# The output gate's matmuls in the attention levels of a hybrid diffusion step: one product behind each chunk in place of eight pieces behind the steps

## The chip, the cores and the metric

The kernel runs on one core of a Trainium2 chip. The metric is the device time of one execution in microseconds (us). Everything is computed in float32.

## The reference, cut to what matters

One layer of a diffusion backbone is applied to 512 sample tokens and 128 context tokens (640 in all, D_MODEL 1024). After RMSNorm and an adaptive modulation, one projection `h @ w_in` feeds two mixers that run side by side: an S5 state-space model, and HGRN2, a gated linear recurrence with 4 heads of 128 channels. Both are projected back, merged by gates, projected and added to x; a top-2 mixture of 16 experts and a last RMSNorm follow. The change touches the HGRN2 part:

```python
shift1, scale1, gate1, shift2, scale2, gate2 = adaln(cvec, w_ada, b_ada)   # silu(c) @ w_ada + b_ada
u, q_in, f_fwd, f_bwd, i_in, g_out, gate_s5, gate_hg = jnp.split(h @ w_in, IN_SPLITS, axis=-1)
...
att = jnp.einsum('bhtd,bhsd,bhtsd->bhts', qb, kb, decay)       # decay: exp of differences of cumulated log gates
o = jnp.einsum('bhts,bhsv->bhtv', att, vb) + jnp.einsum('bhtd,bhdv->bhtv', qb * jnp.exp(bcum), S)
...
o = o.reshape(bsz, L, HG_WIDTH) * norm_w.astype(f32) * jax.nn.silu(g_out.astype(f32))
```

`g_out` is the output gate: 512 columns of `h @ w_in`, needed only when the outputs `o` are ready.

## The kernel before, in words

The program is written engine by engine, and semaphores tie the engines together; the order in each engine's block is the order of execution. The 640 tokens are five chunks of 128. Weights come from DRAM as a stream of tiles of 1024 x 128 into a ring of six slots (`weight_ring`). SyncE issues tile t (L443) once `tile_used` shows that tile t - 6 was given back; TensorE gives tiles back by an increment that rides on a later matmul (`free_tiles`, `first`).

The HGRN2 attention matrices `att` are built without dividing by small decays: for each of two directions, seven levels split every chunk into halves of 64, 32, ... 1 tokens. The 14 pairs of direction and level are the steps (`STEPS`, L405). A step goes as follows.

- VectorE (from L1165): subtracts cumulated log gates in two halves into `exp_tmp` (L1176 and L1179 forward, L1177 and L1180 backward); takes the five products of the step before out of PSUM (`take_nodes`, L1157, a predicated copy into `att`); waits for the exponential; multiplies keys and queries with it in two halves into `node_x` (L1187, L1188) and signals `node_ready`.
- ScalarE (from L719): one exponential over `exp_tmp` (L708) a step, and behind it now and then the copy of a finished product out of PSUM (L616).
- TensorE (from L1681): waits for `node_ready`, and for each of the five chunks multiplies `node_x` with itself, four heads into one PSUM bank (L1689). The two banks 6 and 7 alternate, and `dve_bank` holds chunk c until VectorE has copied chunk c - 2.

TensorE has more to do than that, and fills in work behind the five chunks of steps 0 to 11, in four rounds i = s // 3 of three steps. In the first step of a round, `ada` (L1471) computes up to four tiles of the second modulation, `silu(c) @ w_ada`. In the second and the third, `half_project` (L1456) computes half the tokens (a = 0, then a = 1; 320 tokens, eight matmuls over the contraction) of one 128-column tile of the output gate `g_out`. The second step also ends with `select` (L1482), tiny matmuls that turn the rows of `ada` into columns; VectorE adds the bias to them (`vectors`, L975) before the next step's subtractions. ScalarE takes the rows of `ada` in steps with n % 3 == 1, and the finished gate tile in steps with n % 3 == 0 one round later:

```python
exp_in_place(3 + n)
if n % 3 == 1 and n < 12:
    ...
    take_rows(raw3_job(i), ada_rows, end_tiles(i))
elif n % 3 == 0 and n > 0:
    take(g_job(n // 3 - 1), halves(g_hg[:, n // 3 - 1, :]), ACT.Copy)
```

These products use three pairs of banks, 0 to 5, in turn; `act_bank` waits until ScalarE has taken the job three before. The tiles of round i are `T_FILL + 5 i` and up: first those of `ada`, then one of the gate. Behind step 13 TensorE starts the merge gates (`gate(0)`) and then the outputs (`outputs`, L1500 and L1503).

A matmul of float32 shows as two records in the profile: one chunk is 4 matmuls or 8 records, one product of the gate is 1 matmul or 2 records, a half of a gate tile is 16 records.

Of the kernel before, what the change touches and what calls it, by code (L numbers as in the profile page):

```python
# [32 lines left out]
KD = D // P  # L33
# [3 lines left out]
HALF = TOK // 2  # L37
CH = TOK // P
# [27 lines left out]
T_ADA1, T_U, T_Q, T_FF, T_FB, T_V, T_ADA2, T_GLU, T_FILL, T_MERGE = 0, 16, 20, 24, 28, 32, 36, 54, 56, 74  # L66
TILES = T_MERGE + 3 * KD
RING = 6
# [3 lines left out]
GRP = 4  # L72
# [18 lines left out]
def hybrid_step(nc, x_t, x_rows, pos_rows, small, const, masks, stream, w_out, norm_f, hg_state, router_w,  # L91
                w_gate, w_up, w_down, y_rows, s5_new, hg_new):
    ctx = ExitStack()
    with ctx:
# [41 lines left out]
        h_t = put("h_t", [P, KD, TOK])  # L136
        ring0 = top[0]
        ring = put("weight_ring", [P, RING, KD, P])
# [93 lines left out]
        def pair(job):  # L232

            n = job % 3
            return ps[:, 2 * n:2 * n + 2, 0:HALF]
# [44 lines left out]
        for_act = sem("for_act")  # L280
# [66 lines left out]
        n = 0  # L347
# [6 lines left out]
        n = 0  # L354
# [54 lines left out]
        def raw3_job(i):  # L409

            return A["fill"] + 2 * i

        def g_job(i):
            return A["fill"] + 2 * i + 1
# [8 lines left out]
        def end_tiles(i):  # L423
            return min(GRP, ADA_END - GRP * i)
# [984 lines left out]
        def _(pe):  # L1409
            mm = nc.tensor.matmul  # L1410

            def act_bank(job):

                if job >= 3:
                    pe.wait_ge(act_took, job - 2)
# [7 lines left out]
            def free_tiles(n=1):  # L1423

                owed[0] += n

            def first(ins):
                if owed[0]:
                    ins.then_inc(tile_used, owed[0])
                    owed[0] = 0  # L1430

            def tile(t):
                pe.wait_ge(tile_in[t % RING], 16 * (t // RING + 1))
                return ring[:, t % RING, :, :]
# [16 lines left out]
            def half_project(job, t, a, used=1):  # L1451

                act_bank(job)
                w = tile(t)
                for k in range(KD):
                    last = mm(pair(job)[:, a, :], w[:, k, :], h_t[:, k, a * HALF:(a + 1) * HALF], start=(k == 0),  # L1456
                              stop=(k == KD - 1))
                    if k == 0:
                        first(last)
                if a == 1:  # L1460
                    last.then_inc(for_act, 1)
                    free_tiles(used)

            def ada(job, t0, count):

                act_bank(job)
                for j in range(count):
                    w = tile(t0 + j)
                    for k in range(KD):
                        rows = slice(32 * (k % 4), 32 * (k % 4) + 32)  # L1470
                        last = mm(pair_flat(job)[rows, 0, j * P:(j + 1) * P], csil[:, k, :], w[:, k, :],  # L1471
                                  start=(k < 4), stop=(k >= 4))
                        if k == 0:
                            first(last)
                    free_tiles()
                last.then_inc(for_act, 1)
# [43 lines left out]
            for k in range(KD):  # L1520
                for a in range(2):
                    last = mm(pair(A["ss1"])[:, a, :], ones, x_sq[:, k, a * HALF:(a + 1) * HALF], start=(k == 0),
                              stop=(k == KD - 1))
# [5 lines left out]
            for i in range(4):  # L1529
                last = select(V["ada1"], RAW1[i], ada_rows1[i], GRP * i, GRP)  # L1530
# [6 lines left out]
            for n in range(8):  # L1537
# [4 lines left out]
                for i in range(8):  # L1542
                    last = nc.tensor.transpose(pair_flat(job)[:, i // 4, (i % 4) * P:(i % 4) * P + P],
                                               gpre[d][:, ri, 8 * half + i, :, :].rearrange("p s c -> p (s c)"), ident)
# [4 lines left out]
            for n in range(8):  # L1549
# [3 lines left out]
                for i in range(8):  # L1553
                    pr = 8 * half + i
                    for g2 in range(2):
                        last = mm(pair(job)[g2 * STATE:(g2 + 1) * STATE, i // 4, (i % 4) * NB:(i % 4 + 1) * NB],  # L1556
                                  gt[:, d, ri, pr, g2 * STATE:(g2 + 1) * STATE], uf[:, 2 * pr + g2, :], start=True,
                                  stop=True)
# [4 lines left out]
            for n in range(4):  # L1563
# [3 lines left out]
                for jj in range(2):  # L1567
                    j = 4 * (n // 2) + 2 * jj + g2
                    rows = slice(g2 * STATE, (g2 + 1) * STATE)
                    for d in range(2):  # L1570
                        for r in range(4):
                            pr = 4 * (j // 2) + r
                            for ri in range(2):
                                last = mm(bank(job)[32 * r:32 * r + 32, (2 * jj + d) * P:(2 * jj + d + 1) * P],
                                          bbar[rows, ri, d, pr * GC:pr * GC + 32],
                                          m_lhs[rows, d, ri, pr, d:d + BLK, :].rearrange("p t c -> p (t c)"),
                                          start=(ri == 0), stop=(ri == 1))
# [9 lines left out]
            for c in range(CH):  # L1587
                job = A["v"] + c
                act_bank(job)
                for m in range(4):  # L1590
                    for k in range(KD):
                        last = mm(pair_flat(job)[:, 0, m * P:(m + 1) * P], h_t[:, k, c * P:(c + 1) * P],  # L1592
                                  ring[:, slots[m], k, :], start=(k == 0), stop=(k == KD - 1))
# [9 lines left out]
            for n in range(4):  # L1603
                job = A["y"] + n
                act_bank(job)
                for i in range(4):
                    for g2 in range(2):
                        last = mm(pair(job)[:, g2, i * NB:(i + 1) * NB], wt[:, i, 2 * n + g2, :],
                                  uf[:, 2 * (4 * n + i) + g2, :], start=(i == 0), stop=False, skip_group_check=True)
                        if i == 0 and g2 == 0:  # L1610
                            first(last)
                for i in range(4):
                    pr = 4 * n + i
                    for ri in range(2):
                        for d in range(2):
                            col = d * 32 + ri * PAIRS + pr
                            for lo, hi in ((0, NB),) if d == 0 else ((0, SB), (SB, NB)):
                                for g2 in range(2):
# [6 lines left out]
                                    else:  # L1625
                                        rhs = xh[rows, NB - 1:SB - 1:-1, col]
                                    last = mm(pair(job)[:, g2, i * NB + lo:i * NB + hi], lhs, rhs, start=False,  # L1627
                                              stop=(i == 3 and ri == 1 and lo > 0), skip_group_check=True)
                last.then_inc(for_act, 1)
            dve_bank(V["ada2"])  # L1630
            for i in range(5):
                ada(A["ada2"] + i, T_ADA2 + GRP * i, min(GRP, ADA_MID - GRP * i))
                if i >= 1:
                    last = select(V["ada2"], A["ada2"] + i - 1, ada_rows2[i - 1], GRP * (i - 1), GRP)
# [5 lines left out]
            for m in range(4):  # L1640
# [3 lines left out]
                for k in range(4):  # L1644
                    for a in range(2):
                        last = mm(pair(job)[:, a, :], w[:, 4 * (m % 2) + k, :], g_t[:, k, a * HALF:(a + 1) * HALF],  # L1646
                                  start=(k == 0), stop=(k == 3))
# [5 lines left out]
            for d in range(2):  # L1653
                pe.wait_ge(kd_ready, d + 1)
                for c in range(CH):
                    job = A["kt"] + d * CH + c
                    act_bank(job)
                    for h in range(HEADS):
                        last = nc.tensor.transpose(pair_flat(job)[:, 0, h * P:(h + 1) * P],
                                                   node_x[d][:, h, c * P:(c + 1) * P], ident)  # L1660
# [4 lines left out]
                for n, c in enumerate((0, 1, 2, SCH) if d == 0 else (3, 2, 1, SCH)):  # L1665
                    job = V["kv"] + 4 * d + n
                    dve_bank(job)
                    for h in range(HEADS):
                        last = mm(bank(job)[:, h * P:(h + 1) * P], kd_t[:, c, h, :], v[:, c, h * P:(h + 1) * P],
                                  start=True, stop=True)  # L1670
# [10 lines left out]
            for s in range(len(STEPS)):  # L1681
                pe.wait_ge(node_ready, s + 1)
                x = node_x[s % 2]
                for c in range(CH):
                    job = node_job(s, c)
                    dve_bank(job)
                    for h in range(HEADS):
                        both = x[:, h, c * P:(c + 1) * P]
                        last = mm(bank(job)[:, h * P:(h + 1) * P], both, both, start=True, stop=True)  # L1689
                        if c == 0 and h == 0:  # L1690
                            first(last)
                    last.then_inc(for_dve, 1)
                i = s // 3
                if i < 4:
                    tiles = T_FILL + (GRP + 1) * i
                    if s % 3 == 0:
                        ada(raw3_job(i), tiles, end_tiles(i))
                    else:
                        half_project(g_job(i), tiles + end_tiles(i), s % 3 - 1)
                    if s % 3 == 1:  # L1700
                        dve_bank(end_job(i))
                        select(end_job(i), raw3_job(i), ada_rows, 0, end_tiles(i)).then_inc(for_dve, 1)
# [297 lines left out]
```

## Time and profile before

| what | us |
|---|---|
| runs shown (3): median | 1643.74 |
| lowest and highest | 1624.27, 1645.22 |
| the profiled execution | 1636.57 |
| its span, first to last instruction | 1634.8 |
| TensorE matmul busy in the span | 1454.9 (89%) |
| VectorE busy | 521.1 (32%) |
| ScalarE busy | 296.0 (18%) |
| a tile of `weight_ring`, issue to landing, median | 5.5 |

The rows below are from the profiled execution. "x" and a number is the count of instructions in a row. PE is TensorE's matmuls, PEld its weight loads, DVE VectorE, ACT ScalarE, SPq SyncE's queue. PEclk is the share of full clock that was granted to TensorE.

### The profile page before, as it was taken

To read this page: it belongs to the slowest core of one execution; us is meant where nothing else is said; L and a number is where in the kernel's file an instruction comes from. 1 tells how busy PE (TensorE), PEld (TensorE's weight loads), DVE (VectorE), ACT (ScalarE), POOL (GpSimd) and SP (SyncE) were. 2 spreads that over 40 slices of the span, in tenths; PEclk is the share of its full clock that TensorE was granted. 3 is DMA by queue.
4 is the path that set the end of the run, shared out by engine and by line. 5 is a ranking of instruction groups with operands and counts; after the bars stand their busy time and mean duration, and the time that the engine had idled before them with its cause. 6 is when DMAs were issued, how large, how long until landed. Compare 5 with 4: busy or idle time off the path is not lost.

```text
span 1634.8 us, 46409 instructions
## 1 busy us (share of the span) xinstructions
PE 1454.9 (89%) x20350; PEld 1097.7 (67%) x20351; DVE 521.1 (32%) x1101; ACT 296.0 (18%) x511; POOL 107.3 (7%) x167
## 2 busy tenths in 40 slices
PE   4999899876888899999994599999999999999994
PEld 3677689745777776667443477786777767668662
DVE  4824880266777532111245111010101101001014
ACT  2314001232222340000011011111111111111112
POOL 0060120100000000000000100000000000000002
PEclk9999899677999999999996799999999999999997
DMA  9278241440231002214117893592593999999975
GB/s 361 77 222 294 60 85 53 164 157 28 68 114 39 26 1 77 77 39 180 39 38 294 300 389 134 189 394 99 218 401 135 396 351 395 343 393 354 345 294 197
DMA packets 87335, 319.72 MB, mean 196 GB/s; under 512 B 11088, under 2 KB 11344, under 8 KB 87024
## 3 DMA queue, kind: packets, MB, share of 16 engines
q1 hardware_dynamic: 72288, 270.05, 43.2%
q0 software_dynamic: 12592, 41.00, 8.2%
q10 hardware_dynamic: 2400, 7.87, 1.8%
q8 instruction: 43, 0.70, 0.2%
q14 instruction: 12, 0.10, 0.0%
HBM read 283.72 MB, written 33.06 MB: 194 GB/s over the span
## 4 chain that ended last, share of the span: by engine, by line
PE 71%; DVE 10%; DMA 10%; SPq 4%; issue 2%; ACT 2%; POOL 1%; POOLq 0%; DVEq 0%; ACTq 0%
PE ps L1839 20%; PE ps L1456 10%; PE ps L1826 9%; DMA expert_w<-in_w_down 7%; PE ps L1444 7%; PE ps L1744 4%; PE ps L1780 4%; SPq L488 4%; PE ps L1689 3%; PE ps L1592 2%; DMA weight_ring<-in_stream 2%; PE ps L1627 2%; PE ps L1646 1%; PE ps L1809 1%; PE ps L1556 1%
## 5 line engine op out<-in xcount | busy, mean ns | idle before, releaser
L1839 PEld LDWEIGHTS ps<-x_block_t,expert_w 128*64 128x64 f32 x14336 | 427.8, 139 | 40.0 <-issue 35.2
L1839 PE MATMUL ps<-x_block_t,expert_w 128*64 128x64 f32 x14336 | 432.2, 223 | 18.9 <-DMA expert_w<-in_w_up 10.4
L1826 PE MATMUL ps<-expert_w,act_t 128*64 128x512 f32 x896 | 209.2, 598 | 4.3 <-DMA expert_w<-in_w_down 4.0
L1389 DVE TENSOR_TENSOR act_t<-silu_tmp,ps 128x64 f32<-128x64 f32 x224 | 49.6, 221 | 401.7 <-ACT silu_tmp L826 401.7
L1456 PE MATMUL ps<-h_t,weight_ring 128*128 128x320 f32 x640 | 176.7, 432 | 0.0
L1456 PEld LDWEIGHTS ps<-h_t,weight_ring 128*128 128x128 f32 x640 | 120.7, 190 | 52.6 <-issue 5.7
L1444 PE MATMUL ps<-h_t,weight_ring 128*128 128x320 f32 x512 | 143.3, 443 | 3.6 <-ACT h_t L637 3.6
L1826 PEld LDWEIGHTS ps<-expert_w,act_t 128*64 128x64 f32 x896 | 58.0, 136 | 109.6 <-issue 107.3
L1444 PEld LDWEIGHTS ps<-h_t,weight_ring 128*128 128x128 f32 x512 | 99.7, 196 | 46.2 <-issue 7.3
L826 ACT ACTIVATE silu_tmp<-ps 128x64 f32<-128x64 f32 x224 | 50.2, 224 | 414.5 <-PE ps L1839 414.5
L1689 PE MATMUL ps<-node_x 128*128 128x128 f32 x560 | 74.1, 291 | 30.2 <-DVE att L1157 16.0
L1689 PEld LDWEIGHTS ps<-node_x 128*128 128x128 f32 x560 | 69.5, 203 | 35.0 <-DVE att L1157 18.5
L1393 DVE COPY y_block<-ps 128x512 f32<-128x512 f32 x28 | 19.4, 692 | 213.7 <-PE ps L1826 213.7
L588 POOL DMA_DIRECT2D y_sorted<-y_block x56 | 29.6, 529 | 655.6 <-DVE y_block L1393 630.9
L1780 PE MATMUL ps<-w_out_sb,merged 128*128 128x512 f32 x160 | 69.3, 593 | 1.7 <-DVE merged L1251 1.7
L1471 PE MATMUL ps<-weight_ring,c_silu 128*32 128x128 f32 x768 | 37.7, 352 | 30.0 <-DMA weight_ring<-in_stream 29.8
L1780 PEld LDWEIGHTS ps<-w_out_sb,merged 128*128 128x128 f32 x160 | 30.2, 190 | 39.0 <-issue 39.0
L708 ACT ACTIVATE exp_tmp<-exp_tmp 128x2560 f32<-128x2560 f32 x16 | 37.4, 2337 | 86.6 <-DVE exp_tmp L1179 47.7
L1471 PEld LDWEIGHTS ps<-weight_ring,c_silu 128*32 128x32 f32 x768 | 25.6, 137 | 39.5 <-DMA weight_ring<-in_stream 24.2
L813 ACT ACTIVATE x_block_t<-ps 128x512 f32<-128x512 f32 x29 | 17.3, 597 | 179.2 <-PE ps L1809 179.2
L1157 DVE COPY_PREDICATED att<-masks,ps 128x256 f32<-128x256 uint8 x70 | 35.0, 523 | 27.9 <-PE ps L1689 27.9
L575 POOL DMA_INDIRECT x_sorted<-h,router_ints x10 | 11.0, 1105 | 499.5 <-DVE router_ints L1358 496.8
(321 smaller groups left out, 1325.4 us busy)
## 6 DMA issues: line engine op xcount, KB each, us to landing
expert_w<-in_w_gate SPq DMA_DIRECT2D x128, 512.0 KB, 9.7
expert_w<-in_w_up SPq DMA_DIRECT2D x128, 512.0 KB, 11.5
expert_w<-in_w_down SPq DMA_DIRECT2D x128, 512.0 KB, 15.2
weight_ring<-in_stream SPq DMA_DIRECT2D x98, 512.0 KB, 5.5
x_sorted<-zero POOLq DMA_DIRECT2D x18, 512.0 KB, 18.3
x_block<-x_sorted ACTq DMA_DIRECT2D x30, 256.0 KB, 6.4
y_sorted<-y_block POOLq DMA_DIRECT2D x56, 128.0 KB, 5.5
y_sorted<-zero POOLq DMA_DIRECT2D x9, 512.0 KB, 29.4
```

Of the source, the lines that this page charges most:

```text
L488: sp.dma_start(w_slot[3 * f + 2][:, :, :], w_down[bass.ds(e, 1), f, :, :, :] .rearrange("a p k c -> p (a k) c")).then_inc(dn_in[f], 16)
L708: nc.scalar.activation(ex[:, :, :], ex[:, :, :], ACT.Exp).then_inc(e_exp, 1)
L826: nc.scalar.activation(silu[:, f % 2, :], ps[:, f % 2, 0:MB], ACT.Silu).then_inc(silu_ready, 1)
L1389: vec.tensor_tensor(act_t[:, f, :], silu[:, f % 2, :], ps[:, 2 + f % 2, 0:MB], ALU.mult)\
L1444: last = mm(pair(job)[:, a, :], w[:, k, :], h_t[:, k, a * HALF:(a + 1) * HALF], start=(k == 0), stop=(k == KD - 1))
L1456: last = mm(pair(job)[:, a, :], w[:, k, :], h_t[:, k, a * HALF:(a + 1) * HALF], start=(k == 0), stop=(k == KD - 1))
L1471: last = mm(pair_flat(job)[rows, 0, j * P:(j + 1) * P], csil[:, k, :], w[:, k, :], start=(k < 4), stop=(k >= 4))
L1689: last = mm(bank(job)[:, h * P:(h + 1) * P], both, both, start=True, stop=True)
L1744: last = mm(bank(job)[:, 0:HALF], br[:, 4 * w + k, :], y[:, k, a * HALF:(a + 1) * HALF], start=(k == 0), stop=(k == 3))
L1780: last = mm(bank(job), merged[:, k, c * P:(c + 1) * P], wo[:, k, 512 * half:512 * half + 512], start=(k == 0), stop=(k == KD - 1))
L1826: last = mm(ps[MB * half:MB * half + MB, 4, :], act_t[:, f, :], w_slot[3 * f + 2][:, 4 * half:4 * half + 4, :].rearrange("p k c -> p (k c) ...
L1839: last = mm(ps[cols, 2 * w + f % 2, 0:MB], w_slot[3 * f + w][:, k, cols], x_blk_t[:, k, :], start=(k == 0), stop=(k == KD - 1))
```

## The change

The eight `half_project` pieces go, and a function `gate_product(n)` takes their place: product n (0 to 63) is one matmul of tile i = n // 16, token half a = n // 8 % 2, contraction block k = n % 8. One is issued behind each chunk of the steps, as long as n = 5 s + c is below 64. The wait for the tile and for the banks stands at the first product of a tile, the signal to ScalarE and the tile's return at its sixteenth. The order inside a tile, its ring slot and its banks are the same as before. So the gate tile of round i is used from chunk n = 16 i on, ahead of the `ada` tiles of the same round, and is finished in steps 3, 6, 9 and 12 (chunks 0, 1, 2 and 3). `ada` and `select` stay where they were. VectorE's, ScalarE's, GpSimd's and SyncE's programs are not changed.

```diff
+            def gate_product(n):
+
+                i, a, k = n // 16, n // 8 % 2, n % 8
+                t = T_FILL + (GRP + 1) * i + end_tiles(i)
+                if n % 16 == 0:
+                    act_bank(g_job(i))
+                    tile(t)
+                last = mm(pair(g_job(i))[:, a, :], ring[:, t % RING, k, :], h_t[:, k, a * HALF:(a + 1) * HALF],
+                          start=(k == 0), stop=(k == KD - 1))
+                if k == 0:
+                    first(last)
+                if n % 16 == 15:
+                    last.then_inc(for_act, 1)
+                    free_tiles()
...
                     last.then_inc(for_dve, 1)
+                    if CH * s + c < 64:
+                        gate_product(CH * s + c)
                 i = s // 3
                 if i < 4:
-                    tiles = T_FILL + (GRP + 1) * i
                     if s % 3 == 0:
-                        ada(raw3_job(i), tiles, end_tiles(i))
-                    else:
-                        half_project(g_job(i), tiles + end_tiles(i), s % 3 - 1)
+                        ada(raw3_job(i), T_FILL + (GRP + 1) * i, end_tiles(i))
                     if s % 3 == 1:
                         dve_bank(end_job(i))
                         select(end_job(i), raw3_job(i), ada_rows, 0, end_tiles(i)).then_inc(for_dve, 1)
```

## Rows read from the trace of the kernel before

**Rows 1.** The core: span in us, mean granted clock.
```profile
core 0: 1634.8 us, clock 0.944
```

**Rows 2.** Windows: length, then busy us (instructions) of each engine, PEclk, DMA share, GB/s.
```profile
398.00:562.00 164.00, 132.96 (x1012) 115.28 (x1012) 123.47 (x139) 45.13 (x26) 0.00 (x0) 0.95 0.18 60
562.00:700.00 138.00, 137.56 (x553) 96.67 (x554) 34.09 (x67) 29.18 (x35) 0.00 (x0) 1.00 0.14 50
```

**Rows 3.** Timeline, VectorE in step 0: start, duration, what, [idle before, releaser].
```profile
407.03 1.49 DVE L1187 TENSOR_TENSOR node_x<-k_fwd,exp_tmp 128x1280 f32<-128x1280 f32 x1
...
412.77 0.77 DVE L1157 COPY_PREDICATED att<-masks,ps 128x256 f32<-128x256 uint8 x2
414.45 0.45 DVE L1157 COPY_PREDICATED att<-masks,ps 128x256 f32<-128x256 uint8 x1 [0.91 <-PE ps L1689]
...
416.24 0.45 DVE L1157 COPY_PREDICATED att<-masks,ps 128x256 f32<-128x256 uint8 x1 [0.45 <-PE ps L1689]
416.59 1.48 DVE L1187 TENSOR_TENSOR node_x<-k_fwd,exp_tmp 128x1280 f32<-128x1280 f32 x1
```

**Rows 4.** Timeline, TensorE in step 1 (matmuls, one row of weight loads).
```profile
419.52 1.86 PEld L1689 LDWEIGHTS ps<-node_x 128*128 128x128 f32 x16 [1.70 <-DVE node_x L1188]
419.52 2.05 PE L1689 MATMUL ps<-node_x 128*128 128x128 f32 x16 [1.43 <-DVE node_x L1188]
422.80 2.94 PE L1689 MATMUL ps<-node_x 128*128 128x128 f32 x24 [1.23 <-DVE att L1157]
425.58 4.47 PE L1456 MATMUL ps<-h_t,weight_ring 128*128 128x320 f32 x16
429.89 0.95 PE L1482 MATMUL ps<-constants,ada_rows 128*128 128x2 f32 x8
```

**Rows 5.** Timeline, VectorE and ScalarE in steps 2 and 3.
```profile
426.12 1.48 DVE L1187 TENSOR_TENSOR node_x<-k_fwd,exp_tmp 128x1280 f32<-128x1280 f32 x1
430.94 0.17 DVE L975 TENSOR_TENSOR mod<-ps,small_params 128x8 f32<-128x8 f32 x1 [1.94 <-PE ps L1482]
437.76 1.49 DVE L1187 TENSOR_TENSOR node_x<-k_fwd,exp_tmp 128x1280 f32<-128x1280 f32 x1
...
441.73 0.70 ACT L616 ACTIVATE g_out<-ps 128x640 f32<-128x640 f32 x1 [5.32 <-PE ps L1456]
443.61 2.34 ACT L708 ACTIVATE exp_tmp<-exp_tmp 128x2560 f32<-128x2560 f32 x1 [1.17 <-DVE exp_tmp L1179]
```

**Rows 6.** Timeline, other steps: TensorE before steps 0, 5, 13; VectorE.
```profile
409.98 2.05 PE L1689 MATMUL ps<-node_x 128*128 128x128 f32 x16 [3.78 <-DVE node_x L1188]
...
456.82 1.49 DVE L1187 TENSOR_TENSOR node_x<-k_fwd,exp_tmp 128x1280 f32<-128x1280 f32 x1
465.43 4.57 PE L1689 MATMUL ps<-node_x 128*128 128x128 f32 x24 [2.00 <-DVE att L1157]
470.57 1.52 DVE L1187 TENSOR_TENSOR node_x<-k_fwd,exp_tmp 128x1280 f32<-128x1280 f32 x1
...
521.12 1.49 DVE L1187 TENSOR_TENSOR node_x<-q,exp_tmp 128x1280 f32<-128x1280 f32 x1
532.30 1.49 DVE L1187 TENSOR_TENSOR node_x<-q,exp_tmp 128x1280 f32<-128x1280 f32 x1
538.04 1.30 DVE L1157 COPY_PREDICATED att<-masks,ps 128x256 f32<-128x256 uint8 x2
542.52 1.52 DVE L1187 TENSOR_TENSOR node_x<-q,exp_tmp 128x1280 f32<-128x1280 f32 x1
545.48 7.58 PE L1689 MATMUL ps<-node_x 128*128 128x128 f32 x40 [3.53 <-DVE node_x L1188]
```

**Rows 7.** Timeline of SyncE's queue: the tiles of the ring.
```profile
353.79 0.33 SPq L443 DMA_DIRECT2D weight_ring<-in_stream  x1
...
417.15 3.36 SPq L443 DMA_DIRECT2D weight_ring<-in_stream  x4
```

**Rows 8.** Window inside step 5 (columns as in rows 2).
```profile
466.20:469.50 3.30, 3.30 (x18) 3.30 (x17) 1.45 (x2) 0.91 (x1) 0.00 (x0) 0.50 0.02 5
```

## The prediction

> **What bounds the kernel now.** I read the core's span and the windows by stage first: one core, 1634.8 us [rows 1]; in the 164 us of the attention levels TensorE is busy 132.96 us at a mean granted clock of 0.95, VectorE 123.47 us. Neither is full, so a chain between the two sets the pace there. Behind it, from 562 us, TensorE is busy 137.56 of 138 us [rows 2], so a delay of the levels goes through to the end uncut. Then the timeline of the levels. I count a step s from M, the start of its first multiplication (L1187). VectorE multiplies twice, subtracts twice for step s+1, then copies the five chunks of step s out of PSUM. In step 0 M is 407.03, copies 0 and 1 run together from 412.77, copy 2 has waited 0.91 us for TensorE, the last copy starts at 416.24, and M of step 1 is 416.59: 9.56 us later [rows 3]. TensorE shows why the copies wait: in step 1 chunks 0 and 1 start at 419.52 (M + 2.93), and chunk 2 only at 422.80 (M + 6.21), after 1.23 us of idle, since two banks alternate and it needs copy 0 out of the way. Three chunks then run to 425.58, 0.93 us each by these starts, 0.90 by the copies behind them (from 414.45 to 416.24 are two) [rows 3, 4]. So the path of a plain step is multiplications, subtractions, copy 0, chunks 2 to 4, last copy: 9.53 us (416.59 to 426.12). The eight gate products of steps 1 and 2 stand behind chunk 4, mostly under VectorE's work. But in steps 1, 4, 7 and 10 the small select matmuls run behind them, here at 429.89; VectorE needs their result (its addition L975 at 430.94) before it subtracts, and M goes from 426.12 to 437.76, 11.64 us: 2.11 over a plain step [rows 4, 5].
>
> **The change, part by part.** 64 products, so far eight pieces of eight, become one behind each of the first 64 chunks: five in each of steps 0 to 11, four in step 12. Matmuls, weights and bytes stay the same. A piece takes from 425.58 to 429.89, 4.31 us, so a product is 0.54 us [rows 4].
>
> Products 0 and 1 of a step: with them chunks 0 and 1 end at M + 2.93 + 2 x 0.90 + 2 x 0.54 = M + 5.81, and chunk 2 can't start before M + 6.21. They fill the 1.23 us of idle and cost nothing; with that cover gone, 1.08 us a step. Products 2 and 3 stand between chunks 2, 3 and 4, on the path: 1.08 us. Product 4 ends at M + 6.21 + 3 x 1.44 = M + 10.53, and TensorE isn't wanted before about M + 13.5: free. Steps 0 to 12: 13 x 1.08 = +14.0 us. The trace has no product between two chunks. From below it could cost 0 (if product and chunk overlapped), from above 0.70, with the 0.16 us by which a piece's last result comes later than its last issue (4.47 against 4.31). Groups follow each other without a gap in rows 4, so I take 0.54; for the pair in all steps the ends are 0 and +18.
>
> The select: it now ends at M + 10.5 + 0.8, before VectorE's next multiplications do. Of the 2.11 us only VectorE's own 0.17 and a hand-over stay, 0.2: 1.9 saved in each of three steps. The last select has half the matmuls and M goes from 521.12 to 532.30, 11.18 us [rows 6]: 1.45. Together -7.15 us. Bounds: -8 and, if the products push the select past M + 13.5 at the lower clock, -4.
>
> The ada tiles (steps 0, 3, 6, 9) keep their place, now behind product 4: under 2 us of TensorE, ending near M + 12.3, before M + 13.5. Nothing; under a lower clock up to 1 us each.
>
> ScalarE copies a finished group (0.70 us, from 441.73, 0.2 behind TensorE's last issue) ahead of an exponential (2.34 us, from 443.61) [rows 5]. The four groups of sixteen ended at the end of steps 2, 5, 8 and 11; now they end at chunk 0 of step 3, chunk 1 of 6, chunk 2 of 9 and chunk 3 of 12. Queued behind the copy on ScalarE is the exponential for which VectorE's next multiplications wait; its input is ready at M + 5.85. Step 3: group at M + 4.4, nothing. Step 6: M + 5.8, copy until 6.7, exponential until 9.1, still ahead of the last copy. Step 9: M + 6.21 + 1.44 = 7.65, then 0.2, 0.70 and 2.37: 10.92, against 10.61 by the copies: +0.3. Step 12: copies of the two finest levels are slower (two take 1.30 us, not 0.77) [rows 3, 6], chunk 2 starts at M + 6.5, the group ends at M + 9.4, the exponential at M + 12.7, against 10.22 + 1.08 = 11.3 (M was 532.30, then 542.52): +1.4. Together +1.7 us, between 0 (the exponential proves covered) and 4 (steps 6 and 9 at a lower clock).
>
> Weights: the first group's tile is wanted at about 411 us in place of 425. SyncE issued it at 353.79. The next group's is the last of four issued from 417.15 on, and would be wanted from 442 us [rows 7]. Tiles are given back up to one step later, on SyncE's queue and nothing else. Cost 0; from above one landing, 5.5 us, for each of four groups.
>
> At unchanged clock: 14.0 - 7.15 + 1.7 = +8.6 us.
>
> **The clock.** In the levels the granted clock is 0.50, the 1.2 GHz level, in two places: 466.2 to 469.5 [rows 8], where the chunks at 465.43 came after 2.00 us of idle, and step 13, after 3.53 us of idle, whose five chunks take 7.58 us in place of 4.5 [rows 6]. Before 409.98 an idle of 3.78 us passed without a fall that cost anything [rows 6]. So two of three gaps of 2 us or more cost the clock, and 1.43 us (before 419.52 [rows 4]) did not. Their price: the step from 456.82 to 470.57 took 13.75 us, against 11.64 + 0.6 for slower copies: 1.5; step 13: 3.1. The change closes the gap in mid-step (1.23 to 0.40 us) and opens a larger one at its end: from M + 10.5 to M + 13.5, 3.0 us in steps 2, 5, 8, 11; 2.2 us behind the select; 1.2 us behind ada tiles; some 5 us ahead of step 13, which stays slow. Eight gaps of 2.2 to 3.0 us, two of three: five falls at 1.5 us, 7.5, against the one of before: +6 us. From below none, -1.5; from above eight at 3.1, +23.
>
> The Trainium skill (TensorE: Matmul & The Clock Gate, "What's actually happening") says that the lower rate is the default and that recent activity of the array releases it. The rows bear it out so far as both falls come after idle time. By that rule alone the same matmuls spread more evenly should help the clock and not hurt it, which would make the clock's term -1.5 or less in place of +6.
>
> **Sum.** 8.6 + 6 = +14.6 us on the profiled execution, whose time is 1636.57 (span 1634.8): 1651. The median of the runs shown, 1643.74, lies 7.2 above that execution and the fastest 12.3 below it; the forecast stands on the execution, the range allows for both.
>
> **The rivals.** A, the clock holds: for it, 3.78 us once passed unpunished and each busy stretch gets longer; against it, 2.00 us sufficed once. 8.6 - 1.5 = +7, or +4 if step 13 keeps its clock too: 1641 to 1644.
>
> B, it ends faster than before, because products 2 and 3 hide. The place is the stretch from chunk 2 to the last copy. If chunks were bound by their weight loads (1.86 us of loads in a pair that takes 2.05 [rows 4]), a product's 320 columns could stream under the loads of the next chunk. It decides when the path's term falls under 7.15 - 1.7 = 5.45 us, that is when 0.66 of each 1.08 us hides. Full hiding: 1636.6 - 5.45 = 1631. Against it: the piece behind chunk 4 saved nothing, its eight products took 4.31 us.
>
> C, the clock stays low for longer: at the lower level TensorE works without a pause, the group's end, ScalarE's copy and the exponential slip too, and each of eight gaps costs what step 13 does: 8.6 + 23 = +32, 1668. For it: once low, step 13 never recovered within its five chunks. Against: at 466.2 us the fall lasted for less than one step.
>
> D, it doesn't do what it says: products wait for a tile, and TensorE stands in mid-step. For it only that the ring's order must hold; against it the rows of SyncE. Four landings of 5.5 us on top of the forecast: +37, 1673.
>
> **How the numbers follow.** Forecast (+9 to +20) 0.62; A 0.20; B 0.07; C 0.08; D 0.03. The predicted time is the first's, 1651. The range, 1636 to 1665, holds A and the forecast at either end, the median's distance of 7 above, and parts of B and C. 2% (33 us) is about what a measurement of this kernel can tell from no change. Slower by more needs D or C at its worst, 0.04; faster would need more than all stalls that the change touches, 0.01; within, 0.95.
>
> **What would show each step.** Plain steps of 10.6 us from L1187 to L1187 where they were 9.53; 10.8 where they were 11.64; the wait of L975 gone; 0.4 us of idle before chunk 2; ScalarE waiting for a group in steps 9 and 12 and the exponential behind it late; about 3 us of idle ahead of chunk 0 in steps 3, 6, 9, 12 and more low stretches of the clock. Wrong would be plain steps of 9.5 us (B), many steps above 13 us (C), idle in front of products (D). If steps at full clock don't sum to 7 to 10 us more, my path is wrong, whatever the total says.

## The result, and the profile after

| | before | changed |
|---|---|---|
| median of 32 runs each | 1640.08 | 1653.93 |
| lowest to highest | 1621.02 to 1648.78 | 1635.42 to 1665.35 |
| ratio, 95% interval | | 1.0074 [1.0051, 1.0098] |
| the profiled execution | 1636.57 | 1654.22 |
| its span | 1634.8 | 1652.5 |

The change makes the kernel slower: by 13.9 us by the medians, by 0.7%, some 12 us, by the ratio. The ratios, here and with the experiments, leave out executions over 1.5% above the fastest of their kernel, the medians hold all of them. Forecast were 14.6 us and a time of 1651.

In the changed kernel the line of the chunks' matmuls is L1704 (it was L1689), that of the gate products L1471, of `select` L1497, of `ada` L1486. First the kernel before, from step 0's first multiplication to step 13's last copy. Then the changed kernel: the windows of the levels and of the stage behind them, to be held against [rows 2], and again the stretch from step 0's first multiplication to step 13's last copy:

```profile
407.03:553.83 146.80, 117.45 (x944) 102.61 (x945) 111.12 (x128) 37.72 (x22) 0.00 (x0) 0.97 0.19 65
```

```profile
398.00:577.00 179.00, 140.20 (x1012) 119.20 (x1012) 125.64 (x143) 41.93 (x24) 2.04 (x3) 0.90 0.17 57
580.00:718.00 138.00, 137.66 (x553) 96.70 (x554) 34.01 (x66) 29.08 (x35) 0.00 (x0) 1.00 0.15 50
...
410.00:571.00 161.00, 126.75 (x941) 108.28 (x942) 111.42 (x129) 37.38 (x22) 0.00 (x0) 0.89 0.17 59
```

The stage behind is the same to 0.1 us (137.66 against 137.56 us busy), and from the last copy to the end of the span it is 1081.5 us (from 570.99) where it was 1081.7 (from 553.10), so what the levels lose arrives at the end. The granted clock in the levels fell from 0.95 to 0.90, from the first multiplication to the last copy from 0.97 to 0.89.

The intervals from one step's L1187 to the next, in us, read off the timeline of VectorE of each profile:

| step | 0 | 1 | 2 | 3 | 4 | 5 | 6 | 7 | 8 | 9 | 10 | 11 | 12 | sum |
|---|---|---|---|---|---|---|---|---|---|---|---|---|---|---|
| before | 9.56 | 9.53 | 11.64 | 9.53 | 9.53 | 13.75 | 10.26 | 9.57 | 11.65 | 9.54 | 9.53 | 11.18 | 10.22 | 135.5 |
| changed | 13.17 | 10.61 | 11.57 | 10.61 | 10.60 | 12.04 | 11.12 | 10.64 | 11.86 | 11.90 | 11.87 | 11.66 | 12.63 | 150.3 |

So 14.8 of the 17.7 us between the two spans arise there. Step 0 begins at 407.03 before and at 410.12 after the change, although nothing ahead of it was edited: those 3.1 us are not the change's.

TensorE in steps 1 and 2 of the changed kernel (timeline; start, duration, what, and in brackets the idle time ahead):

```profile
426.23 1.16 PE L1704 MATMUL ps<-node_x 128*128 128x128 f32 x8 [0.89 <-DVE node_x L1188]
427.22 0.70 PE L1471 MATMUL ps<-h_t,weight_ring 128*128 128x320 f32 x2
427.76 1.05 PE L1704 MATMUL ps<-node_x 128*128 128x128 f32 x8
428.65 0.70 PE L1471 MATMUL ps<-h_t,weight_ring 128*128 128x320 f32 x2
429.51 1.16 PE L1704 MATMUL ps<-node_x 128*128 128x128 f32 x8
430.50 0.70 PE L1471 MATMUL ps<-h_t,weight_ring 128*128 128x320 f32 x2
431.04 1.05 PE L1704 MATMUL ps<-node_x 128*128 128x128 f32 x8
...
433.91 0.95 PE L1497 MATMUL ps<-constants,ada_rows 128*128 128x2 f32 x8
436.85 2.08 PE L1704 MATMUL ps<-node_x 128*128 128x128 f32 x8 [1.99 <-DVE node_x L1188]
```

A product takes 0.54 us from start to start (430.50 to 431.04), a chunk 0.89 (427.76 to 428.65). Chunk 2 starts at 429.51, 6.22 us behind M (423.29), as it did before [rows 4]: the two products behind chunks 0 and 1 disappeared in the old gap. From there a chunk and its product take 1.43 or 1.44 us, where a chunk alone took 0.90. Then comes the new idle time, 1.99 us ahead of step 2, and the chunk at 436.85 takes 2.08 us instead of 1.16.

VectorE there:

```profile
432.13 0.44 DVE L1157 COPY_PREDICATED att<-masks,ps 128x256 f32<-128x256 uint8 x1 [0.98 <-PE ps L1704]
433.57 0.44 DVE L1157 COPY_PREDICATED att<-masks,ps 128x256 f32<-128x256 uint8 x1 [0.99 <-PE ps L1704]
433.90 1.48 DVE L1187 TENSOR_TENSOR node_x<-k_fwd,exp_tmp 128x1280 f32<-128x1280 f32 x1
...
436.82 0.17 DVE L975 TENSOR_TENSOR mod<-ps,small_params 128x8 f32<-128x8 f32 x1
```

The copies now wait 0.98 us each for TensorE where the last ones waited 0.45 [rows 3]; the addition L975 waits for nothing, where it waited 1.94 us [rows 5].

ScalarE at steps 9 and 12, VectorE behind it, and TensorE's last step:

```profile
521.28 0.70 ACT L616 ACTIVATE g_out<-ps 128x640 f32<-128x640 f32 x1 [12.41 <-PE ps L1471]
521.88 2.33 ACT L708 ACTIVATE exp_tmp<-exp_tmp 128x2560 f32<-128x2560 f32 x1
524.24 1.49 DVE L1187 TENSOR_TENSOR node_x<-q,exp_tmp 128x1280 f32<-128x1280 f32 x1 [0.20 <-ACT exp_tmp L708]
...
557.44 0.70 ACT L616 ACTIVATE g_out<-ps 128x640 f32<-128x640 f32 x1 [12.95 <-PE ps L1471]
558.04 2.33 ACT L708 ACTIVATE exp_tmp<-exp_tmp 128x2560 f32<-128x2560 f32 x1
560.40 1.49 DVE L1187 TENSOR_TENSOR node_x<-q,exp_tmp 128x1280 f32<-128x1280 f32 x1 [1.34 <-ACT exp_tmp L708]
...
563.35 7.60 PE L1704 MATMUL ps<-node_x 128*128 128x128 f32 x40 [5.06 <-DVE node_x L1188]
```

The exponential starts where the copy ends, and VectorE starts where the exponential ends, 0.20 and 1.34 us late. Step 13 is as slow as before (7.60 against 7.58 us [rows 6]).

Windows on some low stretches of the clock (PEclk is the third number from the end):

```profile
412.50:419.20 6.70, 6.13 (x22) 5.35 (x23) 4.20 (x5) 2.34 (x1) 0.00 (x0) 0.50 0.00 0
436.40:439.60 3.20, 2.75 (x10) 2.54 (x11) 3.13 (x4) 0.00 (x0) 0.00 (x0) 0.50 0.00 0
470.50:473.70 3.20, 3.20 (x14) 2.81 (x13) 2.84 (x3) 0.97 (x1) 0.00 (x0) 0.50 0.00 0
528.50:531.80 3.30, 3.30 (x13) 2.71 (x12) 2.35 (x4) 1.70 (x1) 0.00 (x0) 0.50 0.52 159
```

The first follows the 3.78 us of idle ahead of step 0, which were there before the change as well and then cost nothing [rows 6]. The others follow the new gaps at the ends of steps. Not every such gap had one: TensorE was idle for 2.78 us ahead of step 3 (until 448.41) and for 2.99 us ahead of step 6 (until 481.69), and both steps kept the full clock.

### The profile page after: what moved, and what is told of

Its sections match the earlier page's. It is cut to its first block, busy times and chain, and to the rows that moved or that the text cites. A ratio compares the mean times of both kernels' runs of the same rounds, so it can differ in the third digit from the quotient of the medians.

```text
span 1652.5 us, 46405 instructions
## 1 busy us (share of the span) xinstructions
PE 1470.0 (89%) x20350; PEld 1109.1 (67%) x20351; DVE 521.9 (32%) x1101; ACT 295.6 (18%) x511; POOL 107.3 (6%) x167
## 4 chain that ended last, share of the span: by engine, by line
PE 70%; DVE 10%; DMA 10%; SPq 4%; ACT 2%; issue 2%; POOL 1%; POOLq 0%; DVEq 0%; ACTq 0%
PE ps L1853 19%; PE ps L1840 9%; PE ps L1456 8%; DMA expert_w<-in_w_down 7%; PE ps L1444 7%; PE ps L1758 4%; PE ps L1794 4%; PE ps L1704 4%; SPq L488 4%; PE ps L1607 2%; DMA weight_ring<-in_stream 2%; PE ps L1642 2%; PE ps L1471 2%; DVE node_x L1188 1%; PE ps L1661 1%
## 5 line engine op out<-in xcount | busy, mean ns | idle before, releaser
L1444 PE MATMUL ps<-h_t,weight_ring 128*128 128x320 f32 x512 | 144.3, 446 | 2.9 <-ACT h_t L637 2.9
L1456 PE MATMUL ps<-h_t,weight_ring 128*128 128x320 f32 x512 | 140.9, 432 | 0.0
L1444 PEld LDWEIGHTS ps<-h_t,weight_ring 128*128 128x128 f32 x512 | 100.4, 197 | 46.0 <-issue 7.2
L1456 PEld LDWEIGHTS ps<-h_t,weight_ring 128*128 128x128 f32 x512 | 97.0, 190 | 43.7 <-issue 5.7
L1704 PE MATMUL ps<-node_x 128*128 128x128 f32 x560 | 85.8, 304 | 35.0 <-DVE node_x L1188 33.5
L1704 PEld LDWEIGHTS ps<-node_x 128*128 128x128 f32 x560 | 82.3, 217 | 51.2 <-DVE node_x L1188 37.4
L1486 PE MATMUL ps<-weight_ring,c_silu 128*32 128x128 f32 x768 | 37.5, 350 | 30.2 <-DMA weight_ring<-in_stream 30.0
L1486 PEld LDWEIGHTS ps<-weight_ring,c_silu 128*32 128x32 f32 x768 | 25.4, 136 | 40.9 <-DMA weight_ring<-in_stream 24.3
L1471 PE MATMUL ps<-h_t,weight_ring 128*128 128x320 f32 x128 | 50.3, 478 | 0.0
```

The lines of the kernel that those rows point to most:

```text
L1471: last = mm(pair(g_job(i))[:, a, :], ring[:, t % RING, k, :], h_t[:, k, a * HALF:(a + 1) * HALF], start=(k == 0), stop=(k == KD - 1))
```

## The experiments

All were timed beside the kernel before, whose median there was 1641 to 1643 us. Twelve executions stand behind each, six behind experiment 4 and nine behind experiment 6. The steps are read from one execution of each.

**1. Products only where TensorE waited.**

```diff
-                    if CH * s + c < 64:
-                        gate_product(CH * s + c)
+                    if s < 12 and c < 2:
+                        gate_product(16 * (s // 3) + (0, 6, 11)[s % 3] + c)
...
                         select(end_job(i), raw3_job(i), ada_rows, 0, end_tiles(i)).then_inc(for_dve, 1)
+                    for n in range((2, 8, 13)[s % 3], (6, 11, 16)[s % 3]):
+                        gate_product(16 * i + n)
```

> The products only where TensorE waited: one behind chunk 0, one behind chunk 1, the other four or three of each step behind chunk 4, behind ada and select; every gate tile done in the third step of its round, as before. Theory (two products a step on the path cost +14.0 us, the select's move gives 7.15 back, ScalarE's late copy costs 1.5): only the gain stays. Steps at full clock 9.5 us, the steps behind a select 9.7 in place of 11.64; from the multiplications of step 0 to those of step 13 127 to 129 us (before 135.5, after 150.3); 7 to 9 us faster than before, ratio near 0.995. Rival 1 (any product between chunks lengthens the step, the first two as well): steps of 10.6 us, as slow as the changed kernel. Rival 2 (the clock is the main loss of the change): plain steps of 9.5 us but many low stretches, no faster than before.

Measured: ratio 0.9946 [0.9903, 0.9989], median 1634.21; 128.3 us from step 0 to step 13. The timeline of TensorE in steps 1 and 2:

```profile
413.48 2.84 PE L1704 MATMUL ps<-node_x 128*128 128x128 f32 x24
416.15 0.95 PE L1497 MATMUL ps<-constants,ada_rows 128*128 128x2 f32 x8
416.97 1.86 PE L1471 MATMUL ps<-h_t,weight_ring 128*128 128x320 f32 x6
...
422.06 0.70 PE L1471 MATMUL ps<-h_t,weight_ring 128*128 128x320 f32 x2
423.10 2.94 PE L1704 MATMUL ps<-node_x 128*128 128x128 f32 x24 [0.34 <-DVE att L1157]
```

Three chunks in a row again, products at either side; 9.53 to 9.78 us a step up to step 4, 9.73 where 11.64 stood. Both rivals fall: products behind chunks 0 and 1 cost next to nothing, and with none behind chunks 2 and 3 the steps are short again. The kernel is faster than before by about 8.5 us. That gain is not the spreading's: this version also has the select ahead of most products, and experiment 2 has the same gain in the levels from that alone.

**2. Only the select moved ahead, in the kernel before.**

```diff
+                    if s % 3 == 1:
+                        dve_bank(end_job(i))
+                        select(end_job(i), raw3_job(i), ada_rows, 0, end_tiles(i)).then_inc(for_dve, 1)
                     if s % 3 == 0:
                         ada(raw3_job(i), tiles, end_tiles(i))
                     else:
                         half_project(g_job(i), tiles + end_tiles(i), s % 3 - 1)
-                    if s % 3 == 1:
-                        dve_bank(end_job(i))
-                        select(end_job(i), raw3_job(i), ada_rows, 0, end_tiles(i)).then_inc(for_dve, 1)
```

> The kernel before with the select ahead of the half gate tile in steps 1, 4, 7, 10 and nothing else moved. Theory (what VectorE waited for was the piece ahead of the select): the wait of L975 goes, these steps take 9.7 us in place of 11.64 and 11.18; steps 0 to 13 take 128 to 129 us, 7 us faster than before (ratio 0.996), and TensorE starts the next chunk 0 some 1.5 us late without harm. Rival (the late chunk 0 takes the place of the wait): 1 to 1.5 us of each 1.9 come back as a late copy 1 and chunk 2, at most 2 us faster in all.

Measured: 0.9938 [0.9892, 0.9984], median 1638.57, 4.2 us under the kernel before; 127.4 us from step 0 to step 13. The timeline of step 2:

```profile
423.25 1.48 DVE L1187 TENSOR_TENSOR node_x<-k_fwd,exp_tmp 128x1280 f32<-128x1280 f32 x1
423.52 4.55 PE L1456 MATMUL ps<-h_t,weight_ring 128*128 128x320 f32 x16
...
426.17 0.17 DVE L975 TENSOR_TENSOR mod<-ps,small_params 128x8 f32<-128x8 f32 x1
...
427.91 4.70 PE L1689 MATMUL ps<-node_x 128*128 128x128 f32 x40
...
432.99 1.48 DVE L1187 TENSOR_TENSOR node_x<-k_fwd,exp_tmp 128x1280 f32<-128x1280 f32 x1
```

TensorE comes to chunk 0 at 427.91, 4.66 us behind M and not 2.93, and still the step takes 9.74 us: without its idle time it is just back in time for chunk 2. The term of the select (-7.15) holds, and it needed no spreading: the four steps behind a select are shorter by 1.90, 1.91 and 1.45 us, and step 5 by 3.33, of which 1.4 are its low stretch of the clock, which this execution didn't have (step 10, at 10.05, gives 0.5 back). The levels show the gain more surely than the whole time does: the medians differ by 4.2 us, the ratio says 10.

**3. ScalarE copies the gate tile one exponential later.**

```diff
-                if n % 3 == 1 and n < 12:
+                if n % 3 == 1 and n > 1:
+                    take(g_job(n // 3 - 1), halves(g_hg[:, n // 3 - 1, :]), ACT.Copy)
+                if n % 3 == 1 and n < 12:
...
-                elif n % 3 == 0 and n > 0:
-                    take(g_job(n // 3 - 1), halves(g_hg[:, n // 3 - 1, :]), ACT.Copy)
```

> The changed kernel, but ScalarE copies each finished gate tile one exponential later, so that the exponential of steps 10 and 13 is not queued behind it. Theory: the two waits of L1187 for the exponential, 0.20 and 1.34 us, go and nothing else: steps 0 to 13 1.5 us shorter at the same clock, time within 2 us of the changed kernel. Rival (ScalarE's copy also delays the steps with a low clock): 3 to 4 us shorter.

Measured: 1.0071 [1.0030, 1.0112], median 1651.87. Both waits of L1187 for the exponential are gone, and step 12 takes 11.10 us where it took 12.63. But the sum is 150.9, not 148.8: in this execution the clock fell at other steps or cost more there, as at 2 (13.19 us), 3 (11.77) and 9 (13.17). So the place and the size of the wait are confirmed at step 12; its worth in time stays below what the clock's falls scatter, and the rival's 3 to 4 us can't be told from it by the sum.

**4. Four products a step on the path.**

```diff
-                    if CH * s + c < 64:
-                        gate_product(CH * s + c)
+                    for j in ((), (), (0, 1), (2, 3), (4,))[c]:
+                        if CH * s + j < 64:
+                            gate_product(CH * s + j)
```

> The changed kernel with no product behind chunks 0 and 1, two behind chunk 2, two behind chunk 3, one behind chunk 4: four products a step on the path in place of two, and TensorE's idle time ahead of chunk 2 is open again (1.2 us). Theory: every step 1.08 us longer, plain steps 11.7 us, 13 x 1.08 + 1 = +15 us over the changed kernel, ratio to before near 1.017. Rival (it is the clock, and products cost little by themselves): plain steps at full clock stay near 10.6 us and the time rises by less than 6 us.

Measured: 1.0153 [1.0098, 1.0207], median 1665.89; 163.7 us from step 0 to step 13, 13.4 more than with the change. The timeline of step 1:

```profile
438.99 1.16 PE L1704 MATMUL ps<-node_x 128*128 128x128 f32 x8 [1.23 <-DVE att L1157]
439.99 1.24 PE L1471 MATMUL ps<-h_t,weight_ring 128*128 128x320 f32 x4
440.19 0.45 DVE L1157 COPY_PREDICATED att<-masks,ps 128x256 f32<-128x256 uint8 x1 [0.92 <-PE ps L1704]
441.07 1.05 PE L1704 MATMUL ps<-node_x 128*128 128x128 f32 x8
...
442.16 0.44 DVE L1157 COPY_PREDICATED att<-masks,ps 128x256 f32<-128x256 uint8 x1 [1.52 <-PE ps L1704]
```

TensorE's 1.23 us of idle are back, the copies wait 1.52 us, and the plain steps at full clock take 11.68 to 11.72: 1.08 to 1.1 over the changed kernel's 10.6, which lies 1.08 over 9.53. With experiment 1 that is a line through three points: none, two, four products on the path. The rival falls.

**5. The changed kernel with TensorE's idle time filled.** The added matmuls compute nothing that is used.

```diff
+            def filler(i, count):
+                for _ in range(count):
+                    mm(pair_flat(raw3_job(i))[:, 1, 0:HALF], ones, q[:, 0, 0:HALF], start=True, stop=True)
...
+            act_bank(raw3_job(0))
+            filler(0, 6)
             for s in range(len(STEPS)):
...
                         select(end_job(i), raw3_job(i), ada_rows, 0, end_tiles(i)).then_inc(for_dve, 1)
+                    filler(i, (1, 3, 5)[s % 3])
+                elif s == 12:
+                    filler(3, 8)
```

> The changed kernel with idle time of TensorE filled by matmuls whose results nobody reads (0.54 us each, into a bank that is free then): 6 ahead of step 0, in steps 0 to 11 behind everything else 1, 3 or 5, 8 behind step 12. They end before the next step's input is ready. Theory (9 low stretches of the clock in the levels come from the 2 to 5 us of idle at the steps' ends, and cost about 9 us in steps 0 to 12 and 3 in step 13): the clock stays at full level, steps are 10.6, 10.8 behind a select, 11.1 at the finest levels, 12.6 for the last; 141 to 143 us from step 0 to step 13 in place of 150.3, step 13's chunks 4.5 us and not 7.6; 10 to 12 us faster than the changed kernel, ratio to before near 1.001. Rival (low stretches fall where TensorE has slack, and cost little): the sum stays within 3 us of 150, the time within 3 us of the changed kernel's.

Measured: 1.0054 [1.0022, 1.0086], median 1647.94. One window over the levels, and TensorE behind steps 2 and 12:

```profile
406.00:557.00 151.00, 142.10 (x1041) 112.45 (x1040) 111.31 (x129) 37.37 (x22) 0.00 (x0) 1.00 0.18 63
```

```profile
438.54 2.85 PE L1482 MATMUL ps<-q,constants 128*128 128x320 f32 x10
441.48 1.16 PE L1711 MATMUL ps<-node_x 128*128 128x128 f32 x8
...
546.31 4.47 PE L1482 MATMUL ps<-q,constants 128*128 128x320 f32 x16
551.53 5.20 PE L1711 MATMUL ps<-node_x 128*128 128x128 f32 x40 [0.75 <-DVE node_x L1188]
```

The clock is 1.00 throughout, the steps are 10.6, 10.8 and 12.63 us, and their sum is 142.1, inside the 141 to 143 expected; step 13's chunks take 5.20 us and not 7.60, though not the 4.5 expected. From M of step 0 to the last copy it is 150.3 us (406.49 to 556.76) in place of 160.9 (410.12 to 570.99). In these two executions the 10.6 us are not lost behind the levels: from the last copy to the end it is 1078.5 us here and 1081.5 in the changed kernel. The whole time gained less than the 10 to 12 us expected: 6.0 us by the medians of the two kernels, 3 by the ratios, whose intervals (1.0054 and 1.0074) overlap. So the rival falls by the trace of the levels; by times alone this would be open.

**6. Experiment 1 with fillers ahead of step 0 and behind step 12.**

```diff
+            act_bank(raw3_job(0))
+            filler(0, 6)
...
+                elif s == 12:
+                    filler(3, 6)
```

> The version with products behind chunks 0 and 1 and the rest behind chunk 4, with such fillers in two places only: 6 ahead of step 0 and 6 behind step 12. Theory: steps 0 to 13 stay near 127 us, the chunks of step 13 take 4.5 us and not 5 to 7.6; 1 to 3 us faster than without fillers, ratio to before 0.992 to 0.995. Rival (VectorE's work behind the last chunk sets the start of the outputs whatever the clock): no faster than without fillers.

Measured: 0.9917 [0.9890, 0.9945], median 1626.86, 128.3 us again, chunks of step 13:

```profile
521.15 3.40 PE L1482 MATMUL ps<-q,constants 128*128 128x320 f32 x12
524.85 5.19 PE L1711 MATMUL ps<-node_x 128*128 128x128 f32 x40 [0.31 <-DVE node_x L1188]
```

The levels up to the last copy take 136.5 us, 137.6 without fillers, where the last step had already been partly at full clock. The intervals of 1 and 6 overlap; that 6 beats the kernel before and the changed one is shown, that its fillers add to what experiment 1 had is not.

**7. The products of experiment 6 by room: 2, 4, 4 behind chunk 4 in place of 4, 3, 3.**

```diff
-                        gate_product(16 * (s // 3) + (0, 6, 11)[s % 3] + c)
+                        gate_product(16 * (s // 3) + (0, 4, 10)[s % 3] + c)
...
-                    for n in range((2, 8, 13)[s % 3], (6, 11, 16)[s % 3]):
+                    for n in range((2, 6, 12)[s % 3], (4, 10, 16)[s % 3]):
```

> As the version with products behind chunks 0 and 1 and fillers in two places, but the products behind chunk 4 spread by room: 2 behind ada, 4 behind the select, 4 in the third step, in place of 4, 3, 3. Theory (TensorE is late after ada with four products, 0.2 us each in steps 1 and 4, and 1.9 us of idle ahead of step 6 costs a low stretch and 0.9 us there): steps 1 and 4 take 9.5 us and not 9.77, step 6 10.3 and not 11.19; 126.5 to 127.5 us from step 0 to step 13, 1 us less than before this edit, not to be told in the times. Rival (the gap is not what costs step 6): 11.2 us there again.

Measured: 0.9946 [0.9913, 0.9980], median 1632.47; steps 0 to 13 in 126.9 us; steps 1 and 4 take 9.54 and 9.52, step 6 takes 10.25 where it took 11.19. TensorE ahead of step 6, first in experiment 6, then here:

```profile
455.33 1.58 PE L1711 MATMUL ps<-node_x 128*128 128x128 f32 x8 [1.92 <-DVE node_x L1188]
456.71 1.27 PE L1471 MATMUL ps<-h_t,weight_ring 128*128 128x320 f32 x2
```

```profile
476.16 1.16 PE L1711 MATMUL ps<-node_x 128*128 128x128 f32 x8 [1.38 <-DVE node_x L1188]
477.15 0.70 PE L1471 MATMUL ps<-h_t,weight_ring 128*128 128x320 f32 x2
```

After 1.92 us of idle the product has 1.27 us, after 1.38 us it has its 0.70. The rival falls in these two executions. The levels are the shortest of all, yet the median is not below experiment 6's; the intervals overlap, and its step 0 began at 414.9 us against 393.6, before any difference between the two (last section).

## Why the prediction was right, step by step

Products 0 and 1 free, 2 and 3 on the path, 4 free, 1.08 us a step: right. Plain steps at full clock are 10.6 us, and experiments 1 and 4 give the same 1.08 from either side.

The select, -7.15: right. L975 waits for nothing, steps behind a select take 10.8 us at full clock (experiment 5), and experiment 2 has the gain alone.

ScalarE's queue, +0.3 and +1.4: measured 0.20 and 1.34.

Weights and `ada`, 0: right; no product waits for a tile in any row.

All steps at full clock: forecast +8.6 us. Experiment 5 has 142.1 us there; before had 135.5, of which 1.5 were its one fall. 142.1 - 134.0 = +8.1.

The clock, +6: the size came out near, its make-up was not right. The steps grew by 14.8 us, 8.1 of them at full clock, so the clock has +6.7: 8.2 us of loss in the changed kernel (150.3 - 142.1) against 1.5 before. Of the 8.2, 2.55 stand at step 0, behind a gap that was there before; I don't count them to the change, though one execution can't decide that. 5.6 us remain, in steps 2, 5, 8, 9, 10 and 11, at 0.7 to 1.25 each: six falls at 0.9 us, +4.1 over before, where five at 1.5 us and +6 were forecast. That the term fits is luck, then: step 0 made up for the smaller price. And it scatters: experiment 3's execution, with the same products, lost 10.6 us to the clock in place of 8.2 (150.9 against 140.3, which is experiment 5's sum less the waits for ScalarE).

Two readings of the rows behind this term were wrong as well. "Two of three gaps of 2 us or more" left out a fourth gap of the kernel before, ahead of step 10, that cost nothing:

```profile
514.53 2.05 PE L1689 MATMUL ps<-node_x 128*128 128x128 f32 x16 [2.31 <-DVE node_x L1188]
```

With two of four the same working gives four falls and +4.5 us. And step 13's price, 3.1 us, was measured against chunks of 4.5 us; at full clock they take 5.2 (experiments 5 to 7), so it is 2.4.

Which gaps would have a fall was not foreseen either. All four gaps of 2.0 to 2.4 us behind a select had one (in steps 2, 5, 8 and 11), of the four of 2.8 to 3.0 us (ahead of steps 3, 6, 9 and 12) only the one ahead of step 9, and a sixth came in step 10, behind 2.07 us that no term had. The price of 1.5 us came from step 5 of before, where the low stretch began at chunk 2, on the path. The new ones all begin by the time of chunk 0 and its product, with some 0.3 us of slack ahead of chunk 2 (428.65 + 0.54 to 429.51). That this slack makes the difference fits the rows and was not tested alone. Step 13 stayed slow at both, as forecast.

The time itself, 1651 against a median of 1653.93, is closer than the working deserves: the profiled execution that the forecast stands on was 3.5 us faster than the median of its kernel, and the executions of either kernel spread over 28 to 30 us.

The Trainium skill's rule (TensorE: Matmul & The Clock Gate, "What's actually happening") that recent activity of the array releases the lower rate holds here: with the idle time filled the clock was 1.00. What didn't follow from it is that spreading helps. The spread closed the small gaps in mid-step and lengthened the one at the end, and the granted clock fell from 0.95 to 0.90.

Rival A (the clock holds) is what experiment 5 had to build by hand. B fell by experiment 4. D appears nowhere. C appears in no sum, though a single step lost up to 2.55 us (step 0 of the changed kernel).

## What to carry to other kernels

Work that is added to an engine's idle time is free only if it stands ahead of the wait that ends this time and is done when the wait ends. Before work is spread evenly over a loop, mark in one iteration which stretch lies on the path (here chunks 2 to 4), and put filler work only outside it: with the select out of the way in both, the same 64 products take 142.1 us from step 0 to step 13 when two of each five lie on the path (experiment 5, full clock; 1.5 us of it is ScalarE's queue) and 126.9 to 128.3 us when none does (experiments 1, 6 and 7). And ask what stands behind the filler for no reason: moving four small selects, with the products left in their old pieces, brought the same steps to 127.4 us. Spreading the products added nothing that these runs can tell from noise.

## What the runs showed of the hardware that was not expected

The stretch ahead of the levels is the same program in all these kernels (the fillers of experiments 5 to 7 come at its very end), and still step 0 began between 393.6 us (experiment 6) and 418.7 us (experiment 4). The window of its first 380 us, in experiment 6:

```profile
0.00:380.00 380.00, 319.92 (x2660) 254.12 (x2661) 201.69 (x484) 87.99 (x118) 55.15 (x88) 0.91 0.49 160
```

the same in the changed kernel:

```profile
0.00:380.00 380.00, 324.82 (x2576) 259.12 (x2577) 192.88 (x462) 81.36 (x108) 55.15 (x88) 0.87 0.49 160
```

and in experiment 4:

```profile
0.00:380.00 380.00, 329.93 (x2564) 264.16 (x2565) 187.26 (x460) 79.22 (x107) 55.16 (x88) 0.86 0.48 158
```

| granted clock, first 380 us | 0.91 | 0.90 | 0.87 | 0.89 | 0.88 | 0.87 | 0.86 | 0.86 | 0.86 |
|---|---|---|---|---|---|---|---|---|---|
| step 0 begins, us | 393.6 | 397.4 | 404.1 | 406.5 | 407.0 | 410.1 | 414.4 | 414.9 | 418.7 |
| kernel | exp. 6 | exp. 1 | exp. 2 | exp. 5 | before | changed | exp. 3 | exp. 7 | exp. 4 |

The lower the clock, the later step 0, though not in strict order. The waits of TensorE for weight tiles don't explain it: in the first 390 us they are 30.7 us in the earliest of these executions and 27.0 in the latest. Up to 25 us of one execution thus go, in the main, with how the clock was granted to identical code. That is more than the change itself moved, and the runs of the two kernels spread over 28 and 30 us.

What decides whether a gap makes the clock fall stays open; its length alone doesn't. 3.78 us ahead of step 0 cost nothing before and 2.55 us in the changed kernel, and within the changed kernel's one execution gaps of 2.78 and 2.99 us passed at full clock, while three of 1.99 us were followed by low stretches.
